# Requesting ten of an expert's 21 weight pieces from ScalarE's queue instead of SyncE's

**Profiler page.** One profiled execution on the slowest core, in us unless ns is written; L12 is line 12 of the kernel. 1 busy time (PEld: TensorE's weight loads), 2 busy tenths in 40 slices (PEclk: granted clock), 3 DMA queues, 4 the chain that ended last, 5 costly groups with the idle time before them and its releaser, 6 DMA issues.

```text
span 2384.9 us, 46480 instructions
## 1 busy us (share of the span) xinstructions
PE 2067.5 (87%) x20970; PEld 1421.7 (60%) x20970; DVE 643.8 (27%) x1033; ACT 523.1 (22%) x739; POOL 289.5 (12%) x118
## 2 busy tenths in 40 slices
PE   6888787777876988999887578998999899899998
PEld 6887543333334977999887565554554455445554
DVE  4662321111112742454485422010001001000101
ACT  3521111111113432443453310000000001000101
POOL 4620000000001740000484300000000000000000
PEclk8999678888888999999998788999999999999998
DMA  7322299999997421455433113999999999999992
GB/s 258 107 106 106 105 424 424 424 424 424 424 424 272 142 89 53 142 177 195 175 108 109 69 71 129 385 395 398 396 397 398 394 392 392 397 395 393 384 358 108
DMA packets 210776, 653.52 MB, mean 274 GB/s; under 512 B 6320, under 2 KB 28976, under 8 KB 175536
## 3 DMA queue, kind: packets, MB, share of 16 engines
q1 hardware_dynamic: 210608, 650.94, 70.9%
HBM read 649.86 MB, written 1.05 MB: 273 GB/s over the span
## 4 chain that ended last, share of the span: by engine, by line
PE 65%; DMA 17%; DVE 6%; SPq 6%; ACT 3%; issue 2%; POOL 1%; POOLq 0%; DVEq 0%; ACTq 0%
PE psum L1738 13%; DMA ring<-in_w_up 13%; PE psum L1802 9%; PE psum L504 6%; PE psum L505 5%; PE psum L506 5%; PE psum L1749 5%; SPq L317 5%; PE psum L634 3%; PE psum L1507 3%; DMA ring<-in_moe_w_down 3%; PE psum L2038 2%; PE psum L1773 2%; PE psum L1723 2%; DVE hT L487 1%
## 5 line engine op out<-in xcount | busy, mean ns | idle before, releaser
L1738 PE MATMUL psum<-ring,arena 128*32 128x256 f32 x7168 | 414.8, 384 | 27.2 <-DMA ring<-in_moe_w_gate 14.7
L1738 PEld LDWEIGHTS psum<-ring,arena 128*32 128x32 f32 x7168 | 228.3, 111 | 195.8 <-DMA ring<-in_moe_w_gate 22.0
L553 POOL TENSOR_TENSOR ring_r<-ring,ring_r 128x1024 fp32r<-128x1024 f32 x88 | 224.8, 2572 | 969.0 <-ACT ring_r L543 969.0
L506 PE MATMUL psum<-ring_r 128*128 128x256 f32 x1056 | 301.2, 285 | 0.0
L1802 PE MATMUL psum<-ring,arena 128*32 128x512 f32 (+1 forms) x2912 | 263.4, 511 | 15.6 <-DMA ring<-in_moe_w_down 10.4
L504 PE MATMUL psum<-ring_r 128*128 128x256 f32 x704 | 206.8, 294 | 17.6 <-POOL ring_r L553 9.7
L506 PEld LDWEIGHTS psum<-ring_r 128*128 128x128 f32 x1056 | 205.1, 194 | 0.0
L505 PE MATMUL psum<-ring_r 128*128 128x256 f32 x704 | 201.9, 287 | 0.0
L1802 PEld LDWEIGHTS psum<-ring,arena 128*32 128x32 f32 x2912 | 94.7, 110 | 166.4 <-issue 135.0
L1507 PE MATMUL psum<-ring,arena 128*32 128x512 f32 x1024 | 143.9, 714 | 18.8 <-DMA ring<-in_w_up 18.8
L504 PEld LDWEIGHTS psum<-ring_r 128*128 128x128 f32 x704 | 138.4, 197 | 21.1 <-issue 11.5
(11 more groups left out here) (364 smaller groups left out, 2682.0 us busy)
## 6 DMA issues: line engine op xcount, KB each, us to landing
ring<-in_moe_w_up SPq DMA_DIRECT2D x56, 2048.0 KB, 16.4
ring<-in_moe_w_gate SPq DMA_DIRECT2D x56, 2048.0 KB, 19.2
ring<-in_moe_w_down SPq DMA_DIRECT2D x56, 2048.0 KB, 19.1
ring<-in_w_gate SPq DMA_DIRECT2D x64, 1024.0 KB, 15.5
ring<-in_w_down SPq DMA_DIRECT2D x32, 2048.0 KB, 21.0
ring<-in_w_up SPq DMA_DIRECT2D x64, 1024.0 KB, 19.6
ring<-in_c_w_in SPq DMA_DIRECT2D x8, 2048.0 KB, 8.6
ring<-in_w_in SPq DMA_DIRECT2D x7, 2048.0 KB, 17.4
```

The lines of the kernel that those rows point to most:

```text
L506: return nc.tensor.matmul(out, al, bh, start=False, stop=stop, **kw)
L553: nc.gpsimd.tensor_tensor(lo[:, :, c], w[:, :, c], w_hi[:, :, c].bitcast(F32), ALU.subtract)\
L1738: mm = nc.tensor.matmul(bank("gu".index(what))[n * MORE:(n + 1) * MORE, 0:256], z_Xg[:, x:x + MORE], w[:, k, h, :], start=(k == 0), stop=( ...
```

**Starting point.**

| What | Value |
|---|---|
| Time, median of 3 runs (lowest, highest) | 2378.3 us (2378.13, 2386.31) |
| The profiled execution: time, span | 2386.69 us, 2384.9 us |
| TensorE (PE) busy | 2067.5 us, 87% |
| ScalarE (ACT) busy | 523.1 us, 22% |
| One gate or up product of 64 slots (L1738): 414.8 us for 7168 matmuls, 112 products of 64 | 3.7 us |
| Queue q1, where all weights go: share of the 16 DMA engines over the span | 70.9% |
| Of the chain that ended last: DMA, SyncE's queue | 17%, 6% |

**Task.**

```python
logits = (xt @ w_router).astype(jnp.float32)
top_logits, top_idx = lax.top_k(logits, TOP_K)
gates = jax.nn.softmax(top_logits, axis=-1)
...
hid = (jax.nn.silu(lax.ragged_dot(xs, w_gate, group_sizes))
       * lax.ragged_dot(xs, w_up, group_sizes))
ys = lax.ragged_dot(hid, w_down, group_sizes)
...
out = jnp.einsum('nk,nkd->nd', gates.astype(y.dtype), y)
```

**Modification.** SyncE leaves out the pieces d1 to d6 and u3 to u6 of every expert, the first one too. ScalarE requests them on its own queue, in groups after its work for the units 0 to 4, into the same slots and with the same semaphores. For that it reads the expert's number from SBUF at the start of each expert. `moe2_piece` and `moe2_used` are moved ahead of SyncE's program unchanged.

```diff
+        MOE2_SECOND = {0: (("d", 1),), 1: (("u", 3), ("d", 2)), 2: (("u", 4), ("d", 3)), 3: (("u", 5), ("d", 4)),
+                       4: (("u", 6), ("d", 5), ("d", 6))}
+        second = {MOE2_ORDER.index(x) for group in MOE2_SECOND.values() for x in group}
...
             for m in (1, 2, 3, 5, 6, 4, 0, *range(SLOTS, NP2)):
                 slot = m % SLOTS
+                if m in second:
+                    continue
...
             def moe2_pieces(i, e):
-                for m in range(NP2):
+                for m in sorted(set(range(NP2)) - second):
 
                     sp.wait_ge(*moe2_used(i, m))
                     send(moe2_piece(e, m), m % SLOTS, landed["moe2"][m % SLOTS])
...
+            def load(i, e, u):
+
+                for piece_ in MOE2_SECOND.get(u, ()):
+                    m_ = MOE2_ORDER.index(piece_)
+                    act.wait_ge(*moe2_used(i, m_))
+                    src, k, n = moe2_piece(e, m_)
+                    act.dma_start(ring[:, m_ % SLOTS, 0:k * n].rearrange("p (k n) -> p k n", n=n), src)\
+                        .then_inc(landed["moe2"][m_ % SLOTS], 16)
+
+            def expert(i):
+
+                if isinstance(i, int):
+                    return 0 if i == 0 else act.value_load(expert_of[0:1, i:i + 1], min_val=0, max_val=NE2 - 1)
+                act.reg_alu(item_reg, i, NE2 - 1, op=ALU.bitwise_and)
+                at = act.snap(item_reg, min_val=0, max_val=NE2 - 1)
+                return act.value_load(expert_of[0:1, bass.ds(at, 1)], min_val=0, max_val=NE2 - 1)
+
             def item(i):
 
+                e = expert(i)
                 silu(i, 0)
                 keep_share(i)
                 if is_large(i):
                     silu_more(i, 0)
+                load(i, e, 0)
                 for u in range(1, U):
                     silu(i, u)
                     keep_hidden(i, u - 1)
                     if is_large(i):
                         silu_more(i, u)
+                    load(i, e, u)
                 keep_gathered(i + 1)
                 keep_hidden(i, U - 1)
                 keep_y(i)
```

More of the change, by code:

```diff
@@ L305, in program, with moe2_piece, moe2_used @@
         block = ctx.enter_context(nc.Block())
+        def moe2_piece(e, m):
+            what, u = MOE2_ORDER[m]
+            if what == "d":
+                w = (wd2[bass.ds(e, 1), u * 512:(u + 1) * 512, :] if not isinstance(e, int)
+                     else wd2[e:e + 1, u * 512:(u + 1) * 512, :])
+                return w.rearrange("e (h p c) n -> p (e h) (c n)", h=2, p=P), 2, 2 * D
+            w = wg2 if what == "g" else wu2
+            return (w[bass.ds(e, 1), :, u * 512:(u + 1) * 512] if not isinstance(e, int)
+                    else w[e:e + 1, :, u * 512:(u + 1) * 512]).rearrange("e (k p) n -> p (e k) n", p=P), KC, 512
+        def moe2_used(i, m):
+            what, u = MOE2_ORDER[m - SLOTS]
+            i = i - 1 if m < SLOTS else i
+            if what == "d":
+                return moe_sems["moe2"]["down_done"], i * UNITS + u + 2
+            if is_large(i):
+                return more_done, large_before(i) * UNITS + u + 2
+            return moe_sems["moe2"]["up_done"], i * UNITS + u + 2
+        MOE2_SECOND = {0: (("d", 1),), 1: (("u", 3), ("d", 2)), 2: (("u", 4), ("d", 3)), 3: (("u", 5), ("d", 4)),
+                       4: (("u", 6), ("d", 5), ("d", 6))}
+        second = {MOE2_ORDER.index(x) for group in MOE2_SECOND.values() for x in group}
         @block.sync
@@ L313, in _, with send @@
             sp.dma_start(small[:, :], A["small"]).then_inc(loaded_small, 16)
-            def send(view, slot, landed_sem):
+            def send(view, slot, landed_sem, eng=sp):
                 src, k, n = view
-                sp.dma_start(ring[:, slot, 0:k * n].rearrange("p (k n) -> p k n", n=n), src)\
+                eng.dma_start(ring[:, slot, 0:k * n].rearrange("p (k n) -> p k n", n=n), src)\
                     .then_inc(landed_sem, 16)
@@ L1916, in moe2_scalar @@
             keep_gathered(0)
+            item_reg = act.alloc_register("up_item")
             moe2_items(act, n, item)
```

**Outcome.** Run time stayed within half a per cent, up by 0.2%.

The change makes no practical difference: 2388.73 us after (20 runs, 2382.33 to 2392.37) against 2384.59 us before (20 runs, 2378.11 to 2387.7). The ratio is 1.002 with a 95% interval of 1.0011 to 1.0028: a loss of about 4 us that is clear of the noise of many runs, and well under half a per cent. The profiled executions took 2386.28 us (span 2384.4 us) after and 2386.69 us (2384.9 us) before; each is one draw out of a spread of 10 us, so small differences between the two traces prove nothing.

The account below looks back on a forecast made before the run. The prediction took the 16 full DMA engines to bound the expert stage from about 1500 us. Of some 12 us added on ScalarE, two thirds fall into existing waits, leaving +4 us: 2382 us, range 2348 to 2408.

Parts of the forecast that it names:

- no change: Whole kernel: 2382 us; chances 0.42 within 0.5%, 0.26 faster by over 0.5%, 0.32 slower.
- a request made sooner finds the same full engines: Expert stage from about 1500 us: engines' share 1.04 at 398 GB/s, so freeing SyncE of ten requests in 21 removes nothing.
- The bound on a gain: Expert stage: any gain is limited by TensorE's waits for weights, 14.7 + 11.9 + 10.4 = 37.0 us.
- The price of a higher rate: Expert stage: at 424 GB/s its 352 MB take 830 instead of 885 us, the 37 us go: 2341 us.
- ScalarE at its own queue: ScalarE between silu(u) and silu(u+1): 0 to 3 us per expert, say 12 in all, two thirds in existing waits: +4 us.
- the unfavourable case: ScalarE blocks in most experts' last, threefold group: 11 us less 7.5 slack, 3.5 us in eight experts, 28 us: 2406 us.
- the first reason given: ScalarE's queue fills and holds it 5 to 11 us, while TensorE needs its hidden values some 7.5 us later.
- The second mechanism of the forecast: Expert stage: two streams sharing the engines let a piece needed first land later; no size of its own.

**Why the forecast of "no change" was right, and which of its terms were not.**

**Main cause: the 16 DMA engines were full with one queue, and they are as full with two.** The forecast was that a request made sooner finds the same full engines. The stretch from 1600 to 1700 us moved 398 GB/s at a share of 1.04 before, and 398 GB/s at 1.04 after, with 167.78 MB of the kernel's traffic on the second queue. That this limit, and not the making of requests, held up TensorE was shown by taking bytes away: with one queue, the same order and the same slots, but half of every down piece fetched, the kernel took 2336.22 instead of 2385.22 us, and no wait of TensorE for weights was left. Of the eight experts three have 64 token slots (small) and five 96 (large). A small one and a large one together have 42 pieces of 2.097 MB, 88.1 MB, and at 397 GB/s that is 222 us; the three such pairs before took 219.1, 225.1 and 224.8 us. TensorE's own work in a pair is 122.5 us (a large expert, as long in nearly every kernel measured) and 84.7 us (a small one, when no weights are waited for), 207.2 us. So the pair lasts as long as its bytes take, whoever asks for them.

The Trainium skill says the same in "DMA: Bandwidth & Descriptors", section "Issuing engines are not separate DMA queues": requests of different engines run on the same 16 DMA engines and interleave, and using several saves only the time that the sequencer spends on requesting. This case's trace agrees: 398 GB/s either way, while the median of SyncE's gate requests fell from 1086 to 373 ns.

**The bound on a gain was read too low from the waits.** The forecast took TensorE's 37.0 us of waits for weights as all that could be won. Halving the down pieces won 49.0 us, 47.2 of them in the three small experts. The sum of waits misses that a starved TensorE also works more slowly. These are the sums over the three small experts, of the kernel before, of the same kernel with the down pieces halved, and of the kernel after (length, then busy us):

```profile
sum 301.32, PE 262.33 PEld 132.27 DVE 27.28 ACT 22.46 POOL 0.00; mean PE 87.44 PEld 44.09 DVE 9.09 ACT 7.49 POOL 0.00
sum 254.10, PE 252.19 PEld 130.40 DVE 27.31 ACT 22.47 POOL 0.00; mean PE 84.06 PEld 43.47 DVE 9.10 ACT 7.49 POOL 0.00
sum 306.18, PE 267.26 PEld 137.18 DVE 27.28 ACT 22.20 POOL 0.00; mean PE 89.09 PEld 45.73 DVE 9.09 ACT 7.40 POOL 0.00
```

For the same products TensorE (PE) was busy 10.1 us longer before than with the down pieces halved, at a granted clock of 0.97 to 0.98 instead of 1.00, and 37.0 + 10.1 makes 47.1 of the 47.2 us. A single product shows it: in the kernel after, an up product of 64 matmuls that followed a wait of 3.2 us took 6.38 us at 634 ns each, against 3.66 us at 379 ns elsewhere, and the granted clock of that stretch was 0.66. The length of the experts is the better reading here: a small expert took 100.4 us on average for work that takes 84.7.

**The price of a higher rate was mis-sized the other way.** The forecast had 424 GB/s end all waits, at 2341 us. With as many bytes, but the gate and up pieces read in runs of 8 KB instead of 2 KB, the one queue gave 420 GB/s, and the kernel took 2360.73 us: 24.5 us won, and 20.0 us of waits left. The 55 us that the bytes alone save (830 us for the stage at 424 GB/s instead of 885 at 398) are not all on the path, for in the large experts TensorE sets the pace and the engines slacken (406 GB/s from 1700 us in that run); and the small ones need more than 420 GB/s to reach 84.7 us.

**ScalarE at its own queue: seen as foreseen, but not shown to be the cost.** The forecast gave +4 us, for ScalarE being held by requests for 5 to 11 us while TensorE needs its copy of the hidden values, and for pieces that land later; as the unfavourable case it gave 28 us if each expert lost 3.5. The measured loss is 4.1 us, and ScalarE was indeed held, up to 14 us, with one silu starting after 22.80 us without work. That the size agrees is luck: the 2382 us of the forecast counted from three runs with a median of 2378.3 us, where twenty give 2384.59, and holding, the first reason given, isn't borne out. TensorE's waits for ScalarE's results in the expert stage were 2.6 and 1.9 us with one queue and with two. With the change in the small experts alone, where the long holds are (up to 14.155 us), the ratio was 0.9999 (0.9989 to 1.0008); with one request for each unit, none longer than 467 ns, it was 1.0014 (1.0003 to 1.0025). A likely reason, argued and not shown, is that TensorE waits for weights at those places anyway. The case of 28 us did not come because in the large experts requests hold ScalarE only briefly: with the change in those alone their median was 599 ns for down and 379 ns for up pieces, and the longest took 3.9 us.

**What stays open: the 0.2%.** With the change in the large experts alone the ratio was 1.0005, in the small ones alone 0.9999, in all 1.002. None of these singles it out. The second mechanism of the forecast, two streams letting a piece that is needed first land later, is seen in two other runs. With one request for each unit, ScalarE's down pieces landed in 11.9 us, and 37.9 of TensorE's 39.5 us of waits for weights were for up pieces. With the down pieces halved and two queues, the small experts were 2.2 us longer in sum than with one queue, of which TensorE waited 2.0 us for up pieces that it had not waited for before. Neither shows it to be the loss of the whole change.

The two main traces don't settle it either. Their waits for weights are 37.5 and 37.0 us, and the trace of the kernel after began the stage about 4 us sooner, before ScalarE had requested a piece, so its whole span hides a loss. The small experts took 4.9 us longer in it, and TensorE was busy 4.9 us longer in them, at a lower granted clock (0.98, 0.93 and 0.95 instead of 0.98, 0.98 and 0.97). But the engines moved 397 GB/s there in both kernels, so a slower TensorE may only have filled time in which weights were missing anyway. Reading the expert's number on ScalarE, which the change adds too, was not measured by itself.

**What to carry to other kernels.**

When the share of the DMA engines is at 1 and TensorE waits for weights, ask what the engines could do faster or not do at all: fewer bytes won 49.0 us here and longer runs 24.5 us, while a second queue won none. A request that takes microseconds was here a sign of a queue behind full engines: moving ten of them to another queue made SyncE's shorter and nothing faster. In a kernel that alternates between stretches bound by TensorE and by DMA, read the length of each stretch against TensorE's work in it, rather than adding up the waits.

**What the runs showed of the hardware that was not expected.**

Runs of 8 KB came faster than runs of 2 KB: pieces of 2 MB came at 397 GB/s with two thirds of the bytes in runs of 2 KB, and at 420 with all in runs of 8 KB. The faster pieces also lay in one stretch of memory, and which of the two did it was not measured.

A piece on a queue with little in it landed sooner than one on a long queue, with the same engines full: five down pieces of each expert, alone on ScalarE's queue, landed 10.8 to 12.8 us after the request, while SyncE's in the same run had a median of 19.5 us. With ten of 21 pieces on ScalarE's queue most of the advantage was gone (median 18.3 us, at most 34.6, beside SyncE's 20.1).

TensorE slowed after some short waits and not after others. Two products after waits of 3.2 and 3.3 us took 6.38 and 6.30 us, and the granted clock of the 10 us around them was 0.66 and 0.67 (1 is the level of 2.4 GHz and 0.5 that of 1.2 GHz, so both occurred), as these windows of the kernel after show:

```profile
1840.00:1850.00 10.00, 6.82 (x73) 3.02 (x66) 0.00 (x0) 0.66 (x2) 0.00 (x0) 0.66 1.03 401
1860.00:1870.00 10.00, 8.77 (x92) 3.71 (x96) 0.42 (x1) 0.66 (x2) 0.00 (x0) 0.67 1.03 402
```

A product after a wait of 3.15 us, starting at 1619.20 us, took the usual 3.66 us. Over whole small experts the clock fell further where the same waiting came in fewer pieces: 30 waits of 38.7 us in sum left it at 0.98 in all three (the change in the large experts alone), 11 waits of 39.5 us at 0.93, 0.97 and 0.93 (one request by ScalarE for each unit). These are single traces.
